# The last expert of a mixture-of-experts layer: sample rows passed ahead in column groups, and the sample's two tiles normalised with the prompt's

## The chip, the cores and the metric

The kernel runs on one core of a Trainium2 chip. The metric is the device time of one execution in microseconds. The kernel before takes 2582.87 us, the median of three runs (2581.14 to 2583.02).

## The reference

One layer of an encoder works on two groups of tokens with shared weights, a prompt of 1024 tokens and a sample of 256, all in f32 with a model width of 1024. The change touches only the end of it, the expert-choice layer and the last layer norm:

```python
gate, idx = lax.top_k(aff.T, cap)          # per expert, cap = 128 (prompt), 32 (sample)
xg = hf[idx]
a = jnp.einsum('ecd,edf->ecf', xg, w1)
b = jnp.einsum('ecd,edf->ecf', xg, w3)
out = jnp.einsum('ecf,efd->ecd', jax.nn.silu(a) * b, w2) * gate[..., None]
y = jnp.zeros_like(hf).at[idx.reshape(-1)].add(out.reshape(-1, D))
...
x = _ln(ALPHA * x + g2 * y, ln2_g, ln2_b)
```

There are 16 experts. Each chooses 128 rows of the prompt and 32 rows of the sample. Then every row of both groups is normalised and stored.

## The kernel before

The tokens are ten tiles of 128 rows, tiles 0 to 7 of the prompt and 8 and 9 of the sample. The engines run programs that are written out by hand; they meet in semaphores, and each engine works in the order in which its instructions stand.

**One expert.** SP loads the weights of an expert as six halves of 2 MB (`load_half`): w1 and w3 for the first four column groups, w1 and w3 for the last four, and two halves of w2. The chosen rows lie turned in `xgT`, 128 columns of the prompt and 32 of the sample side by side. `expert` on PE goes through eight column groups j. For each, `gated_pair` multiplies w1 (m = 0) and w3 (m = 1) with all 160 columns of `xgT` into one of two PSUM buffers `ab_ps` (line 2403). ACT takes the silu of one half (line 1160), DVE multiplies it with the other half into `gT` (`gated_silu`, line 1828). PE may be two groups ahead: group j waits for `gT` of group j - 2. An f32 matmul stands as two records in the trace, so a group is 32 records. After the eighth group PE waits for the last `gT`, runs `sample_product` (line 2410, the sample's rows with w2, 32 columns of the array at a time, four groups of columns side by side) and then `prompt_product` (line 2421, two halves h). DVE scales the results (`sample_out`, line 1834), and POOL adds them to the rows `y_rows` in DRAM by an indirect DMA.

Expert 0 is written apart: the sample's choice is not known yet when it begins, so its eight groups pass only 128 columns, and the sample's rows go through w1 and w3 on their own (`sample_gated`, line 2480): there `xgT` of the sample is the weight side of the array, 32 columns for each of four column groups, and 256 columns of w1 or w3 stream past. The result has its features along the free axis, so it is multiplied, turned by two transposes (`turn_sample_g`, line 2487) and copied into `gT`. Experts 1 to 14 are a loop, and expert 15 is one more call of `expert` with 160 columns.

**The end.** When expert 14 has been added to `y_rows`, SP loads the eight prompt tiles into `y_in`, and they are normalised during expert 15, as if that expert gave them nothing: ACT takes the sum of a tile (`summed`, line 1201) and the sum of squares (`squared`, line 1207), DVE the mean (line 1919), the variance and the centred tile (`centred`, lines 1923 and 1925), POOL the power that gives 1/std (`last_power`, line 913), and DVE the finished tile (`finished`, line 1932), which SP stores. This work is dealt out between the gates of groups 3 to 7. The 128 prompt rows that expert 15 did choose were gathered into `chosen_in`. `chosen_half` adds the expert's result to them (lines 1942 to 1947), and they are normalised on their own (`centre`, line 1682; `spread`, line 1688) and scattered over the stored rows in `out` by POOL (line 928).

The sample has no such shortcut. Its two tiles are loaded (line 705) once expert 15's sample rows have been added (POOL, line 922), and they are normalised last: their means stand on DVE between `centre` and `spread` of the chosen rows, and their centring and finishing behind them, with the last two powers on POOL behind the scatter of line 928. `nth_last` numbers the steps in that order.

## Time and profile before

| | |
|---|---|
| median of three runs | 2582.87 us |
| profiled execution, its own time | 2580.9 us |
| its span, first to last instruction | 2579.1 us |
| PE busy, share of the span | 98% |
| DVE, ACT, POOL busy | 40%, 18%, 15% |
| line 2403 (w1 and w3), share of the chain | 21% |
| mean granted clock of PE | 0.993 |

The span is the time from the first to the last instruction of the profiled execution; 1.8 us lie around it. Times in the trace count from the span's start. The page gives each engine's busy time over the whole span; for an edit at the end the timeline of the last 80 us says more. There, expert 15 begins at 2509.83 us and PE's last product at 2549.75 us.

### The profile page before, as it was taken

The page shows a single profiled execution, that of the slowest core. Times are in us where ns is not written, and L with a number is a line of the kernel's source. Part 1 is how long each engine was busy: PE and PEld are TensorE (multiplying, and loading weights), DVE is VectorE, ACT ScalarE, POOL GpSimd, SP SyncE. Part 2 cuts the span into 40 slices and gives each one's busy share as a digit, 9 for nine tenths or more (in the row PEclk, how much of TensorE's full clock was granted, in tenths as well). Part 3 has the DMA queues.
Part 4 walks back from the last instruction along what each step waited for, and adds up shares of the span by engine and source line. Part 5 has one row for each costly group of instructions (what it writes and reads, how often), then busy time and mean ns, then how long its engine had stood idle before and what let it go on. Part 6 is the DMA issues. An engine that isn't in the chain of part 4 may idle for free.

```text
span 2579.1 us, 33176 instructions
## 1 busy us (share of the span) xinstructions
PE 2518.2 (98%) x13428; PEld 1782.3 (69%) x13428; DVE 1032.5 (40%) x1895; ACT 455.6 (18%) x848; POOL 378.6 (15%) x478
## 2 busy tenths in 40 slices
PE   7999999999999999999999999989999999999997
PEld 3555666677777777777775444667888878888785
DVE  2566777422354544455456467851000000000005
ACT  2334776200111100011102112120000000000003
POOL 2334443000000000000050012021111111111113
PEclk9999999999999999999999999999999999999999
DMA  7004112210111101101011072449777787777875
GB/s 273 25 16 122 39 50 85 64 33 25 33 42 32 41 17 42 49 25 41 25 41 53 17 278 90 163 178 347 270 246 259 240 278 267 248 258 240 278 268 204
DMA packets 228991, 342.08 MB, mean 133 GB/s; under 512 B 7312, under 2 KB 108976, under 8 KB 228896
## 3 DMA queue, kind: packets, MB, share of 16 engines
q1 hardware_dynamic: 220704, 318.27, 36.1%
q0 software_dynamic: 8192, 22.49, 3.4%
q8 instruction: 66, 1.08, 0.2%
q14 instruction: 29, 0.24, 0.0%
HBM read 312.66 MB, written 28.08 MB: 132 GB/s over the span
## 4 chain that ended last, share of the span: by engine, by line
PE 92%; ACT 2%; POOL 2%; DVE 1%; DMA 1%; issue 1%; SPq 1%; DVEq 0%; POOLq 0%; ACTq 0%
PE PS L2180 35%; PE PS L2403 21%; PE PS L2421 9%; PE PS L2084 6%; PE PS L2279 5%; PE PS L2175 4%; PE PS L2410 2%; POOL RT L740 2%; PE PS L2126 2%; ACT RT L971 2%; PE PS L2053 1%; DMA R<-in_w_in_dram 1%; PE PS L2349 1%; PE PS L2136 1%; PE PS L2385 1%
## 5 line engine op out<-in xcount | busy, mean ns | idle before, releaser
L2403 PE MATMUL PS<-RQ,R 128*128 128x160 f32 (+1 forms) x3072 | 423.9, 298 | 0.0
L2403 PEld LDWEIGHTS PS<-RQ,R 128*128 128x128 f32 x3072 | 416.6, 190 | 0.4 <-issue 0.4
L2180 PE MATMUL PS<-R,RW 128*128 128x320 f32 x928 | 255.9, 432 | 0.0
L2180 PE MATMUL PS<-RQ,RT 128*128 128x320 f32 x912 | 250.2, 432 | 0.0
L1828 DVE TENSOR_TENSOR RQ<-RQ,PS 128x160 f32<-128x160 f32 (+1 forms) x128 | 40.8, 319 | 481.3 <-ACT RQ L1160 481.3
L2180 PEld LDWEIGHTS PS<-R,RW 128*128 128x128 f32 x928 | 175.9, 190 | 72.8 <-issue 0.2
L2421 PE MATMUL PS<-R,RQ 128*128 128x512 f32 x512 | 224.4, 596 | 0.5 <-DVE RQ L1828 0.5
L2180 PEld LDWEIGHTS PS<-RQ,RT 128*128 128x128 f32 x912 | 172.9, 190 | 71.6 <-issue 0.2
L724 POOL TENSOR_TENSOR carried<-half 128x1 f32<-128x1 f32 x154 | 52.1, 338 | 893.3 <-DVE RQ L1834 492.3
L2421 PEld LDWEIGHTS PS<-R,RQ 128*128 128x128 f32 x512 | 95.8, 190 | 121.0 <-issue 121.0
L2084 PE MATMUL PS<-R,RW 128*128 128x512 f32 (+1 forms) x480 | 176.4, 525 | 2.3 <-DMA R<-in_w_in_dram 2.3
L1160 ACT ACTIVATE RQ<-PS 128x160 f32<-128x160 f32 (+1 forms) x128 | 38.7, 303 | 735.2 <-PE PS L2403 735.2
L2403 PE MATMUL PS<-RQ,RV 128*128 128x160 f32 (+1 forms) x1024 | 149.9, 300 | 1.9 <-ACT RQ L1171 1.1
L2180 PE MATMUL PS<-R,RT 128*128 128x320 f32 x544 | 150.5, 432 | 0.0
L2403 PEld LDWEIGHTS PS<-RQ,RV 128*128 128x128 f32 x1024 | 143.5, 192 | 9.1 <-issue 7.6
L2084 PEld LDWEIGHTS PS<-R,RW 128*128 128x128 f32 x480 | 90.4, 191 | 78.1 <-issue 71.9
L2180 PEld LDWEIGHTS PS<-R,RT 128*128 128x128 f32 x544 | 103.3, 190 | 42.9
L2279 PE MATMUL PS<-RQ,RC 128*128 128x512 f32 x280 | 124.6, 595 | 2.2 <-ACT RC L1121 2.2
L2180 PE MATMUL PS<-RY,RT 128*128 128x320 f32 x448 | 125.2, 432 | 0.0
L1452 DVE TENSOR_TENSOR RQ<-RQ,PS 128x640 f32<-128x640 f32 (+1 forms) x66 | 52.9, 802 | 180.0 <-PE PS L2180 165.6
L796 POOL MEMSET RC<- 128x1312 f32 x1 | 1.2, 1192 | 836.9 <-DVE RV L1452 836.9
L740 POOL TENSOR_SCALAR RT<-RT,small 128x1024 f32<-128x1024 f32 (+1 forms) x39 | 95.5, 2450 | 134.2 <-DVE small L1294 134.2
(358 smaller groups left out, 3021.0 us busy)
## 6 DMA issues: line engine op xcount, KB each, us to landing
R<-in_e_w_dram SPq DMA_DIRECT2D x80, 2048.0 KB, 10.8
RV<-in_e_w_dram SPq DMA_DIRECT2D x16, 2048.0 KB, 7.9
RW<-in_w_in_dram SPq DMA_DIRECT2D x39, 512.0 KB, 4.1
R<-in_w_ada_dram SPq DMA_DIRECT2D x16, 1024.0 KB, 5.1
RT<-in_p_all_dram SPq DMA_DIRECT2D x30, 256.0 KB, 3.2
RT<-in_w_in_dram SPq DMA_DIRECT2D x13, 512.0 KB, 5.3
RY<-in_x_dram SPq DMA_DIRECT2D x10, 512.0 KB, 3.8
y_rows<-RW SPq DMA_DIRECT2D x10, 512.0 KB, 2.8
```

The lines of the kernel that those rows point to most:

```text
L724: own.did(pool.tensor_tensor(carried[:, at:at + 1], half[:, 0:1], half[:, 1:2], ALU.add))
L740: pool.tensor_scalar(st.prob(0), st.prob(0), inverse[:, 2 * v:2 * v + 1], None, ALU.mult).then_inc(scaled_by_pool, 1)
L971: act.activation(st.prob(u), score_ps[u][:, 0:st.keys], ACT.Exp, bias=small[:, u:u + 1], scale=HD ** -0.5, accum_out=sums[:, 2 * v + u:2 * ...
L1452: add = dve.tensor_tensor(dst, c, src, ALU.add)
L2084: last = pe.matmul(dst, h_tile[s][:, k, :], wz[:, k, lo:lo + n], start=k == 0, stop=k == KD - 1)
L2126: end = pe.transpose(PS[:, bank, b * P:b * P + P], st.prob(u)[:, (b0 + b) * P:(b0 + b + 1) * P], ident[:, :])
L2175: last = pe.matmul(dst, a[:, k, :], b[:, k, :], start=k == 0, stop=k == depth - 1)
L2180: last = pe.matmul(dst[:, h, :], a[:, k, :], b[:, k, HN * h:HN * h + HN], start=k == 0, stop=k == depth - 1)
L2279: last = pe.matmul(y_ps[s][:, 512 * h:512 * h + 512], m_tile[s][:, k, :], (wo_first[:, k, :] if k + 1 < KD else wo_last)[:, 512 * h:512 * ...
L2403: last = pe.matmul(ab_ps[j % 2][:, m, 0:n], w_half[c][:, k, (j % 4) * P:(j % 4 + 1) * P], xgT[:, k, 0:n], start=k == 0, stop=k == KD - 1)
L2410: last = pe.matmul(os_ps[32 * j:32 * j + 32, :], gT[:, k, CAP_P:CAP], w_half[4 + j // 2][:, k, QW * (j % 2):QW * (j % 2) + QW], start=k == ...
L2421: last = pe.matmul(op_ps[h], gT[:, k, 0:CAP_P], w_half[4 + h][:, k, :], start=k == 0, stop=k == KD - 1)
```

## The change

PE's part of expert 15 is written out instead of calling `expert`:

- `sample_pair`, which expert 0 uses too, runs the sample's 32 rows against all of w1 and w3 before the first group. All four halves of w1 and w3 are waited for there.
- The eight groups then pass 128 columns instead of 160. They use the two PSUM buffers in the other order (`ab_of`), since the sample pass writes into the first.
- ACT and DVE make the sample's gated rows while group 0 runs; PE turns them before group 1, into the PSUM bank that the turned rows no longer need (`last_gs_ps`), and DVE copies them into `gT` behind the gate of group 0.
- `sample_product` runs behind group 4 instead of behind group 7, and DVE's `sample_out` stands behind `centred(1)` in group 4's share of the normalising.
- POOL issues the sample's add after two powers instead of seven. SP loads the sample's two tiles before the store of tile 2 instead of tile 6.
- DVE's work on tiles 8 and 9 moves ahead of `chosen_half`. Only the chosen rows are left behind it. `nth_last` goes, since the order is now that of the tiles; POOL's powers for tiles 8 and 9 come before that of the chosen rows.

```diff
@@ -300,11 +300,13 @@
         ab_ps = [PS[:, 3 + s, 0:2 * CAP].rearrange("p (a n) -> p a n", a=2) for s in range(2)]
+        ab_of = lambda e, j: ab_ps[(j + 1) % 2 if isinstance(e, int) and e == NE - 1 else j % 2]
         op_ps = [PS[:, 5 + h, :] for h in range(2)]
         os_ps = PS[:, 7, 0:QW]
 
 
         abs_ps = PS[:, 3, :].rearrange("p (m n) -> p m n", m=2)
+        last_gs_ps = PS[:, 2, 0:QW].rearrange("p (c q n) -> p c q n", c=2, q=4)
         silu_s = RQ[:, 7488:7488 + QW]
...
@@ -699,14 +700,14 @@
             for t in range(PT):
-                if t == PT - 2:
+                if t == 2:
                     sp.wait_ge(out_s_added, 16 * NE)
                     for i in range(PT, TILES):
                         sp.dma_start(y_in[i], y_rows[P * i:P * i + P, :]).then_inc(y_landed[i][0], 16)
                 sp.wait_ge(last_ready, t + 1)
                 sp.dma_start(out[P * t:P * t + P, :], y_in[t]).then_inc(out_stored, 16)
             for t in range(PT, TILES):
-                sp.wait_ge(last_ready, nth_last(t) + 1)
+                sp.wait_ge(last_ready, t + 1)
                 sp.dma_start(out[P * t:P * t + P, :], y_in[t]).then_inc(sample_stored, 16)
...
@@ -916,19 +917,18 @@
             indexed(NE - 1, ((add_idx_s[:, :], idx_q),), out_s_added, 16 * (NE - 1))
-            for i in range(PT - 1):
+            for i in range(2):
                 last_power(i)
             pool.wait_ge(out_s_ready, NE)
             pool.indirect_dma_start(out=y_rows.rearrange("t (q n) -> (t q) n", n=QW), out_offset=bass.IndirectOffsetOnAxis(ap=add_idx_s[:, 0:1], axis=0),
                                     in_=out_s, in_offset=None, compute_op=ALU.add).then_inc(out_s_added, 16)
-            last_power(PT - 1)
-            power2(var3_ready, rstd3_ready, ln_cols(2, 1), PT + 1)
+            for i in range(2, TILES):
+                last_power(i)
+            power2(var3_ready, rstd3_ready, ln_cols(2, 1), TILES + 1)
             pool.wait_ge(out_stored, 16 * PT)
-            pool.wait_ge(last_ready, PT + 1)
+            pool.wait_ge(last_ready, TILES + 1)
             pool.indirect_dma_start(out=out, out_offset=bass.IndirectOffsetOnAxis(ap=add_idx_p[:, 0:1], axis=0),
                                     in_=out_p, in_offset=None).then_inc(chosen_rows_stored, 16)
-            for i in range(PT, TILES):
-                last_power(i)
 
@@ -1157,7 +1157,7 @@
                     act.wait_ge(gT_ready, 8 * e + j - 1)
-                act.activation(silu[j % 2][:, 0:n], ab_ps[j % 2][:, 0, 0:n], ACT.Silu).then_inc(silu_done, 1)
+                act.activation(silu[j % 2][:, 0:n], ab_of(e, j)[:, 0, 0:n], ACT.Silu).then_inc(silu_done, 1)
 
@@ -1206,8 +1206,10 @@
 
+            act.wait_ge(sample_ab_done, 2)
+            act.activation(silu_s, abs_ps[:, 0, :], ACT.Silu).then_inc(sample_silu_done, 1)
             for j in range(KD):
-                silu_of(NE - 1, j, CAP)
+                silu_of(NE - 1, j, CAP_P)
                 if j == 3:
@@ -1825,7 +1827,7 @@
                 dve.wait_ge(silu_done, 8 * e + j + 1)
-                dve.tensor_tensor(gT[:, j, 0:n], silu[j % 2][:, 0:n], ab_ps[j % 2][:, 1, 0:n], ALU.mult).then_inc(gT_ready, 1)
+                dve.tensor_tensor(gT[:, j, 0:n], silu[j % 2][:, 0:n], ab_of(e, j)[:, 1, 0:n], ALU.mult).then_inc(gT_ready, 1)
 
...
@@ -1946,8 +1948,13 @@
 
+            dve.wait_ge(sample_silu_done, 2)
+            dve.tensor_tensor(silu_s, silu_s, abs_ps[:, 1, :], ALU.mult).then_inc(sample_g_ready, 1)
             for j in range(KD):
-                gated_silu(NE - 1, j, CAP)
+                gated_silu(NE - 1, j, CAP_P)
+                if j == 0:
+                    dve.wait_ge(sample_g_turned, 2)
+                    dve.tensor_copy(gT[:, :, CAP_P:CAP].rearrange("p (q c) n -> p c q n", c=2), last_gs_ps).then_inc(sample_gT_ready, 1)
                 if j == 3:
@@ -1955,6 +1962,7 @@
                     centred(1)
+                    sample_out(NE - 1, 3 * NE - 2)
                 elif j == 5:
@@ -1973,11 +1981,16 @@
             centred(6)
-            sample_out(NE - 1, 3 * NE - 2)
             finished(5)
             centred(7)
             finished(6)
+            mean(PT)
             finished(7)
+            mean(PT + 1)
+            for i in range(PT, TILES):
+                centred(i)
+            for i in range(PT, TILES):
+                finished(i)
             chosen_half(0)
@@ -1987,14 +2000,8 @@
             centre(out_p, out_p, cols, ln2g_b)
-            for i in range(PT, TILES):
-                mean(i)
-            dve.wait_ge(rstd3_ready, PT + 1)
+            dve.wait_ge(rstd3_ready, TILES + 1)
             spread(out_p, cols, ln2b_b, last_ready)
-            for i in range(PT, TILES):
-                centred(i)
-            for i in range(PT, TILES):
-                finished(i)
 
@@ -2400,7 +2407,7 @@
                 for k in range(KD):
-                    last = pe.matmul(ab_ps[j % 2][:, m, 0:n], w_half[c][:, k, (j % 4) * P:(j % 4 + 1) * P], xgT[:, k, 0:n],
+                    last = pe.matmul(ab_of(e, j)[:, m, 0:n], w_half[c][:, k, (j % 4) * P:(j % 4 + 1) * P], xgT[:, k, 0:n],
                                      start=k == 0, stop=k == KD - 1)
@@ -2474,6 +2481,9 @@
                 pe.wait_ge(xgT_s_copied, 1)
+                sample_pair()
+
+            def sample_pair():
                 for m in range(2):
@@ -2481,10 +2491,10 @@
 
-            def turn_sample_g():
-                pe.wait_ge(sample_g_ready, 1)
+            def turn_sample_g(count=1, dst=gs_ps):
+                pe.wait_ge(sample_g_ready, count)
                 for c in range(2):
-                    last = pe.transpose(gs_ps[:, c, :, :].rearrange("p q n -> p (q n)"), silu_s[:, P * c:P * c + P], ident[:, :])
+                    last = pe.transpose(dst[:, c, :, :].rearrange("p q n -> p (q n)"), silu_s[:, P * c:P * c + P], ident[:, :])
                 last.then_inc(sample_g_turned, 1)
@@ -2495,7 +2505,30 @@
                 expert(e, True)
-            expert(NE - 1, False)
+            e = NE - 1
+            pe.wait_ge(xgT_p_copied, NE)
+            pe.wait_ge(xgT_s_copied, NE)
+            pe.wait_ge(gT_ready, 8 * e)
+            for c in range(4):
+                pe.wait_ge(expert_half_in[c], 16 * NE)
+            sample_pair()
+            for j in range(KD):
+                if j == 1:
+                    turn_sample_g(2, last_gs_ps)
+                if j >= 2:
+                    pe.wait_ge(gT_ready, 8 * e + j - 1)
+                for m in range(2):
+                    last = gated_pair(e, j, m, CAP_P, False)
+                last.then_inc(ab_done, 1)
+                if j == 4:
+                    pe.wait_ge(out_s_ready, e)
+                    for h in range(2):
+                        pe.wait_ge(expert_half_in[4 + h], 16 * NE)
+                    pe.wait_ge(sample_gT_ready, 2)
+                    sample_product(e)
+            pe.wait_ge(gT_ready, 8 * e + 8)
+            pe.wait_ge(out_p_ready, e)
+            prompt_product(e)
```

**PE, expert 15.** From the loop's end to the end of the program before; `RV` and `R` hold halves of the weights, `RQ` the turned rows and `gT`. A row counts matmuls, not records.

```order
L2403 MATMUL PS<-RQ,R 128x160 x8
L2403 MATMUL PS<-RQ,RV 128x160 x8
L2403 MATMUL PS<-RQ,R 128x160 x72
L2410 MATMUL PS<-R,RQ 32x256 x32
L2421 MATMUL PS<-R,RQ 128x512 x16
```

And now, from the last row of the sample pass on:

```order
L2490 MATMUL PS<-R,RQ 32x256 x34
L2410 MATMUL PS<-RQ,RV 128x128 x8
L2410 MATMUL PS<-RQ,R 128x128 x8
L2497 MATMUL PS<-ident,RQ 128x128 x2
...
L2410 MATMUL PS<-RQ,R 128x128 x24
L2417 MATMUL PS<-R,RQ 32x256 x32
L2410 MATMUL PS<-RQ,R 128x128 x48
L2428 MATMUL PS<-R,RQ 128x512 x16
```

The sample's product with w2 (32x256 x32) has moved from behind the last group to behind group 4, and the passes are 128 wide.

**DVE, from the last two tiles of the prompt to the chosen rows.** Before, the first two `chosen_half` rows (lines 1942, 1945) follow the prompt's last tile:

```order
L1834 SCALAR_TENSOR_TENSOR RQ<-PS,gate_s,RQ 128x256
L1932 SCALAR_TENSOR_TENSOR RW<-RW,small,RY 128x1024
L1923 TENSOR_SCALAR small<-small 128x1
L1925 SCALAR_TENSOR_TENSOR RW<-RW,small,RY 128x1024
L1932 SCALAR_TENSOR_TENSOR RW<-RW,small,RY 128x1024 x2
L1942 SCALAR_TENSOR_TENSOR RQ<-PS,gate_p,RQ 128x512
L1945 TENSOR_TENSOR RQ<-RQ,RY 128x512
```

And now:

```order
L1934 SCALAR_TENSOR_TENSOR RW<-RW,small,RY 128x1024
L1921 TENSOR_SCALAR small<-small 128x1
L1925 TENSOR_SCALAR small<-small 128x1
L1927 SCALAR_TENSOR_TENSOR RC<-RC,small,RY 128x1024
L1925 TENSOR_SCALAR small<-small 128x1
L1927 SCALAR_TENSOR_TENSOR RC<-RC,small,RY 128x1024
L1934 SCALAR_TENSOR_TENSOR RC<-RC,small,RY 128x1024 x2
L1944 SCALAR_TENSOR_TENSOR RQ<-PS,gate_p,RQ 128x512
L1947 TENSOR_TENSOR RQ<-RQ,RY 128x512
```

Four passes over the sample's tiles (`RC`) stand ahead of the chosen rows, and `sample_out` (`gate_s`) has left this stretch.

**POOL, the end.** Before and now; the first row is the prompt's powers, the DMA into `y_rows` the sample's add.

```order
L913 TENSOR_TENSOR small<-small,half 128x1 x7
L922 DMA y_rows<-RQ,add_idx_s 5120x256
L913 TENSOR_TENSOR small<-small,half 128x1
L824 TENSOR_TENSOR small<-small,half 128x1
L928 DMA out_dram<-RQ,add_idx_p 1280x1024
L913 TENSOR_TENSOR small<-small,half 128x1 x2
```

```order
L914 TENSOR_TENSOR small<-small,half 128x1 x2
L923 DMA y_rows<-RQ,add_idx_s 5120x256
L914 TENSOR_TENSOR small<-small,half 128x1 x8
L825 TENSOR_TENSOR small<-small,half 128x1
L930 DMA out_dram<-RQ,add_idx_p 1280x1024
```

The add is issued after two powers, and nothing is left behind the scatter into `out`.

## Rows read from the trace of the kernel before

**Rows 1.** The chain that ended last, from 2380 us: start us, us, what

```profile
2456.21 34.77 PE PS L2403 x256
```

**Rows 2.** Timeline of PE, experts 14 and 15: start us, us, engine, line, operation

```profile
2492.40 3.66 PE L2410 MATMUL PS<-R,RQ 128*32 128x256 f32 x64
2495.99 14.00 PE L2421 MATMUL PS<-R,RQ 128*128 128x512 f32 x32
2509.83 2.34 PE L2403 MATMUL PS<-RQ,RV 128*128 128x160 f32 x16
...
2546.16 3.66 PE L2410 MATMUL PS<-R,RQ 128*32 128x256 f32 x64 [1.39 <-DVE RQ L1828]
```

**Rows 3.** Timeline of PE in expert 0, 128-column passes and sample pass

```profile
1708.92 1.95 PE L2403 MATMUL PS<-RQ,R 128*128 128x128 f32 x16
...
1719.83 7.31 PE L2403 MATMUL PS<-RQ,R 128*128 128x128 f32 x64
...
1736.38 0.41 PE L2480 MATMUL PS<-RV,RQ 128*32 128x256 f32 x2 [0.63 <-DVE RQ L1852]
...
1743.42 3.70 PE L2421 MATMUL PS<-R,RQ 128*128 128x512 f32 x8
1746.96 0.38 PE L2487 MATMUL PS<-ident,RQ 128*128 128x128 f32 x2
```

**Rows 4.** Timeline of all engines at expert 15's first column group's end

```profile
2514.37 0.30 ACT L1160 ACTIVATE RQ<-PS 128x160 f32<-128x160 f32 x1 [21.45 <-PE PS L2403]
2514.71 0.32 DVE L1828 TENSOR_TENSOR RQ<-RQ,PS 128x160 f32<-128x160 f32 x1 [3.93 <-ACT RQ L1160]
```

**Rows 5.** Timeline of DVE in expert 15 and after it

```profile
2536.66 0.31 DVE L1828 TENSOR_TENSOR RQ<-RQ,PS 128x160 f32<-128x160 f32 x1
...
2538.61 0.15 DVE L1923 TENSOR_SCALAR small<-small 128x1 f32<-128x1 f32 x1 [0.38 <-ACT RY L1207]
...
2541.92 0.15 DVE L1923 TENSOR_SCALAR small<-small 128x1 f32<-128x1 f32 x1 [0.47 <-ACT RY L1207]
...
2545.69 0.32 DVE L1828 TENSOR_TENSOR RQ<-RQ,PS 128x160 f32<-128x160 f32 x1
...
2563.79 0.75 DVE L1942 SCALAR_TENSOR_TENSOR RQ<-PS,gate_p,RQ 128x512 f32<-128x512 f32 x1 [4.66 <-PE PS L2421]
...
2566.03 0.15 DVE L1984 COPY carry<-half 128x1 f32<-128x1 f32 x1
```

**Rows 6.** Timeline of DVE and POOL at the very end

```profile
2570.21 1.37 POOL L928 DMA_INDIRECT out_dram<-RQ,add_idx_p  x1 [2.12 <-DVE RQ L1688]
...
2572.38 2.48 DVE L1932 SCALAR_TENSOR_TENSOR RC<-RC,small,RY 128x1024 f32<-128x1024 f32 x2 [0.46 <-POOL small L913]
```

**Rows 7.** DMA issues from 2569 us on: KB each, us from issue to landing

```profile
out_dram<-RC SPq DMA_DIRECT2D x2, 512.0 KB, 2.7
out_dram<-RQ,add_idx_p POOLq DMA_INDIRECT x1, 3.7
```

**Rows 8.** Lines L710 (last stores) and L92 (closing): ns min/median/max, first and last start

```profile
L710 SPq DMA_DIRECT2D out_dram<-RC x2: 332/332/333, 2573.7 to 2574.9; - x2
...
L92 POOLq DRAIN  x1: 8082/8082/8082, 2570.8 to 2570.8; - x1
```

**Rows 9.** DMA issues from 2490 to 2500 us: us to landing

```profile
R<-in_e_w_dram SPq DMA_DIRECT2D x2, 2048.0 KB, 10.7
```

**Rows 10.** DMA issues from 2551 to 2566 us: us to landing

```profile
RC<-y_rows SPq DMA_DIRECT2D x2, 512.0 KB, 4.8
y_rows<-RQ,add_idx_s POOLq DMA_INDIRECT x1, 4.9
```

**Rows 11.** Timeline of PE: two earlier waits of PE and what ran behind them

```profile
231.38 3.33 PE L2126 MATMUL PS<-ident,RY 128*128 128x128 f32 x16 [2.82 <-POOL RY L740]
...
1497.51 6.25 PE L2279 MATMUL PS<-RQ,RC 128*128 128x512 f32 x14 [2.17 <-ACT RC L1121]
```

**Rows 12.** Stretch 231 to 233 us: busy by engine, granted clock, DMA share, GB/s

```profile
231.00:233.00 2.00, 1.62 (x8) 1.65 (x9) 1.60 (x4) 0.43 (x1) 1.92 (x5) 0.50 1.10 347
```

More of the change, by code:

```diff
@@ L316, in build @@
         Y_LOADS = ((0,), (1,), (2, 3), (4, 5), (6, 7), (8, 9))
-        nth_last = lambda i: i if i < PT else i + 1
         mod2_by_feature, mod2_rows_turned = sems("mod2_by_feature mod2_rows_turned")
@@ L910, in last_power @@
             def last_power(i):
-                pool.wait_ge(var3_ready, nth_last(i) + 1)
+                pool.wait_ge(var3_ready, i + 1)
                 rstd = last_cols(i)[:, 3:4]
@@ L1928, in finished @@
             def finished(i):
-                dve.wait_ge(rstd3_ready, nth_last(i) + 1)
+                dve.wait_ge(rstd3_ready, i + 1)
                 dve.wait_ge(y_centred, i + 1)
```

## The prediction

> **What bounds the kernel now.** The chain that ended last is read first: up to expert 15 it is PE without a break, 34.77 us for an expert's 256 records of w1 and w3 [rows 1]. Then the end, by the timelines. PE enters expert 15 at 2509.83 and waits once, 1.39 us, for the last gate, since DVE is busy with the normalising when that gate comes due [rows 2]. DVE runs ahead of PE again later: it waits 4.66 us for the second half of the last product, at 2563.79 [rows 5]. So PE sets the time until there. Behind the chosen rows' statistics, done at 2566.03, comes a tail that ends with the span at 2579.1, 13.07 us on: power, `spread`, then the sample's two tiles and their stores [rows 5 to 8].
>
> A difference of 0.2%, 5.2 us, is about what a measurement of this kernel can tell from no change.
>
> **The change, part by part.** Times are on the span of the profiled execution.
>
> *PE.* The sample pass is the same code as in expert 0: from 1736.38 to the next product at 1743.42, 7.04 us. A 128-column record costs (7.31 - 1.95) / 48 = 0.112 us in expert 0 [rows 3], against 34.77 / 256 = 0.136 us at 160 columns. A group of 32 goes from 4.35 to 3.57 us, and eight groups give back 6.2 us. The two transposes cost at most 0.4 us. PE's work thus grows by 7.04 + 0.4 - 6.2 = 1.2 us. The sample's product with w2, 2495.99 - 2492.40 = 3.59 us [rows 2], stays the same and goes behind group 4.
>
> The sample pass replaces 32 riding columns by 32 stationary ones. The Trainium skill ("TensorEngine Tiling (Array Packing)", "When to Use Tiling") recommends exactly this swap with fourfold column tiling for 32 moving columns, and its table of speedups goes up to 4x. By that the sample's part would fall from 6.2 us to an estimated 1.5, and PE would end 5.5 us earlier than in my sum. The rows of expert 0 say 7.04 us, and I take them.
>
> *PE's waits.* At 2509.83 it now wants all four halves of w1 and w3. The last two are issued before expert 14's sample product at 2492.40 and land 10.7 us later [rows 9], so by 2503.1, with 6.7 us to spare: no cost. The turning before group 1 waits for one silu and one product of 256 columns, which have the 3.57 us of group 0 to hide in. If that cover failed, each 128x160 step costs about 0.3 us [rows 4], so under a microsecond.
>
> *Where DVE stands.* Group 5 now ends at 2509.83 + 7.04 + 0.4 + 3.59 + 6 x 3.57 = 2542.3, where it was 2509.83 + 6 x 4.35 = 2535.9. From a group's end to its gate are 0.2 and 0.34 us [rows 4], so gate 5 starts at 2542.8 instead of 2536.66. Behind it DVE has the same list as before: from gate 5 to gate 7 it took 2545.69 - 2536.66 = 9.03 us, of which 0.38 and 0.47 us were waits for ACT's squares [rows 5]. The groups now come in 3.57 us and DVE is further behind, so the second wait goes; the first stays, and grows a little, because gate 5 is no longer late. I take 8.7 us, between 8.2 (no wait) and 9.0 (both). **Gate 7 starts at 2551.5, not at 2545.69.** PE's groups end at 2549.4, so it waits about 2.5 us for this gate where it waited 1.39, and the last product starts at 2552.0 instead of 2549.75 and ends 14.0 us later, at 2566.0.
>
> *What DVE still has then.* Seven `finished` and five `centred`, tiles 8 and 9 among them. Two such passes in a row take 2.48 us and one 1.28 [rows 6], so each further one 1.20: 12 x 1.20 = 14.4 us. The gate itself and nine operations on one column come to about 0.9 us: the 9.03 us above hold six passes (7.2), 0.85 of waiting, and 0.98 for two gates and six of these. So `chosen_half` starts at 2551.5 + 15.3 = 2566.8, after PE's whole product. Each half takes 2566.03 - 2563.79 = 2.24 us [rows 5], and the statistics are done at **2571.3, 5.3 us later than before**. DVE is now the bound; PE has about 3 us to spare before the second half at 2569.0.
>
> *The tail.* From the statistics to the start of POOL's scatter were 2570.21 - 2566.03 = 4.18 us [rows 5, 6]; the scatter lands 3.7 us after it [rows 7]. The closing is what lay behind the last landing before: last store issued at 2574.9, 2.7 us to landing, so 2577.6, and 1.5 us to the end [rows 7, 8]. Sum 9.4 us instead of 13.07: **3.7 us won**.
>
> *Other queues.* `sample_out` stands on DVE behind `centred(1)` and is done at about 2540.5, so POOL's add lands 4.9 us [rows 10] after some 2541. SP waits for it behind the store of tile 1, which is only due at about 2547.4; nothing is held. The tiles' loads, 4.8 us [rows 10], land near 2553, and DVE asks for tile 8's mean only near 2560. POOL's wait for `sample_out` ends before the third variance is there, near 2545.
>
> *PE's clock.* PE's new wait of 2.5 us lies between one of 2.17 us, behind which 14 records of 512 columns took 6.25 us, full speed, and one of 2.82 us, behind which the granted clock stood at 0.50, the lower level of 1.2 GHz, and 16 records took 3.33 us [rows 11, 12]; at full speed 16 such took 1.95 us [rows 3]. It may fall here too, for some 1.4 us. DVE's backlog hides up to 3 us of that: no cost, but the same 1.4 us would be paid in full if DVE were on time.
>
> **Sum.** +5.3 - 3.7 = **+1.6 us** on the span. The profiled execution was 2580.9 us, 2.0 below the median of the runs, so I add the difference to the median: 2582.87 + 1.6 = 2584.5 us.
>
> **The rivals.**
>
> *Weight loads bound the narrow passes (slower).* If a 128-column record in expert 15 kept its 0.136 us, group 5 would end 6 x 0.78 = 4.7 us later and all behind it with it: +6.3, 2589.2 us. It decides from a record of about 0.130 us on, where the sum passes 5.2 us. The Trainium skill ("TensorE: Matmul & The Clock Gate", "Back-to-back issue gap") says that spacing is set by weight load and matmul together, so a narrower matmul need not shorten in proportion. Against it are 64 records in a row at 0.112 us in expert 0 [rows 3], the same tiles in the same shape. Chance 0.05.
>
> *DVE keeps up and PE ends last.* Then the second half starts when the product ends, 2566.0, and the end is 2566.0 + 2.24 + 9.4 = 2577.6: -1.5, 2581.4 us. It needs DVE's list to be 3 us shorter than the rows make it. Chance 0.11.
>
> *The sample pass is cheap.* If the four column groups side by side brought the sample's part to a quarter of the 6.2 us that it cost as riding columns, the pass would take 1.5 us instead of 7.04 and everything behind it come 5.5 us earlier: -3.9, 2579.0 us, and faster by over 0.2% if another 1.3 us went. The 7.04 us of the same code in expert 0 [rows 3] speak against it. This is the tiling page's case of the Trainium skill, above. Chance 0.04.
>
> *POOL closes late.* POOL's closing drain ran 8.08 us from 2570.8 to 2578.9 [rows 8], and the power that DVE waits for at the end was done at 2572.4 [rows 6]. So POOL may need up to 6.5 us after its last instruction, whatever the stores do. The last one is now the scatter's issue, 1.37 us long [rows 6], from 2571.3 + 4.2 = 2575.5: end at 2576.9 + 6.5 + 0.2 = 2583.6, +4.5, 2587.4 us. For it: the drain ends 1.3 us after the last landing. Against it: it may merely wait for SP. Chance 0.07.
>
> *The clock stays low through the last product.* 14.0 us more, less 3 us of cover: +12.6 with the sum, 2595.5 us. Against it: the mean granted clock of the whole run was 0.993, with the waits of rows 11 in it. Chance 0.03.
>
> **How the numbers follow.** The forecast has 0.70; its own bounds (8.2 to 9.0 in DVE's list, some tenths in the tail) give +1 to +2.2 and stay within 0.2%. Slower by over 0.2%: the weight loads and the low clock, and 0.02 of the late close, which is 0.7 us from that bound: 0.10. Faster by over 0.2%: 0.02 of the cheap pass and 0.01 of PE ending last with more on top: 0.03. Same: the remaining 0.87. The range takes in PE ending last with 0.9 us below it for the spread of the runs, and the late close with as much above it: 2580.5 to 2588.3. That leaves out the cheap pass, the weight loads and the low clock, 0.12, and a little at the edges.
>
> **What would show it.** Right: the sample pass of 7.0 us at 2509.8; groups of 3.57 us; gate 7 near 2551.5; DVE without a long wait from gate 5 to the end, and the first `chosen_half` after PE's last product; the scatter into `out` as the last DMA, some 3.7 us before the closing. Wrong: a DVE wait for the last product as before, groups of 4.3 us, or a closing long after the scatter has landed.

## The result, and the profile of the changed kernel

The changed kernel takes 2588.03 us, the median of 22 runs (2585.00 to 2589.64); the kernel before, run in turn with it on the same chips, 2584.27 us (22 runs, 2581.14 to 2586.61). The ratio is **1.0016, with a 95% interval of 1.0011 to 1.0022**: about 4 us slower, 2.8 to 5.7. The prediction had +1.6 us. The interval excludes no change, and it excludes +1.6. The median lies inside the forecast range, at its upper end, and its difference of 0.16% is under the 0.2% that the prediction took for its bound; the interval reaches just past that.

The profiled execution of the changed kernel has a span of 2586.2 us. The spans can't be compared as they stand: the profile before enters expert 15 at 2509.83 us, that of the changed kernel at 2513.40, and in the other profiles of this study, of either family of kernels, it lies between 2512.6 and 2515.0. That spread comes from stretches that the change doesn't touch, such as the next row, of the records that ran 6.25 us before [rows 11] behind the same wait:

The timeline of PE, changed kernel: start us, us, line, operation.

```profile
1498.39 7.92 PE L2286 MATMUL PS<-RQ,RC 128*128 128x512 f32 x14 [2.17 <-ACT RC L1121]
```

The granted clock was 0.59 there from 1498 to 1500 us; in the profile before it was 1.00 from 1497 to 1499. So all times below that are called **"from entry"** count from PE's entry into expert 15. By that clock the kernel before ends at 2579.1 - 2509.83 = 69.3 us and the changed one at 2586.2 - 2513.40 = 72.8: +3.5 us, close to the 3.8 us between the medians.

PE in expert 15, the timeline:

```profile
2513.40 0.41 PE L2490 MATMUL PS<-RV,RQ 128*32 128x256 f32 x2
...
2520.44 2.05 PE L2410 MATMUL PS<-RQ,RV 128*128 128x128 f32 x16
...
2538.72 3.66 PE L2417 MATMUL PS<-R,RQ 128*32 128x256 f32 x64
2542.31 10.98 PE L2410 MATMUL PS<-RQ,R 128*128 128x128 f32 x96
2555.49 15.70 PE L2428 MATMUL PS<-R,RQ 128*128 128x512 f32 x32 [2.19 <-DVE RQ L1830]
```

The sample pass runs from 2513.40 to 2520.44, 7.04 us as in expert 0 [rows 3]. A narrow record costs 10.98 / 96 = 0.114 us. Groups 5 to 7 stand behind the sample's product in one row without a gap, and PE then waits 2.19 us for the last gate, where it waited 1.39 before [rows 2]. The last product takes 15.70 us where it took 14.0. The granted clock was 0.50 from 2557 to 2559 us, its lower level of 1.2 GHz; in the profile before it was 1.00 all through this product.

DVE, the timeline from the gate of group 6 on:

```profile
2551.19 0.28 DVE L1830 TENSOR_TENSOR RQ<-RQ,PS 128x128 f32<-128x128 f32 x1
...
2555.15 0.28 DVE L1830 TENSOR_TENSOR RQ<-RQ,PS 128x128 f32<-128x128 f32 x1
...
2568.00 2.48 DVE L1934 SCALAR_TENSOR_TENSOR RC<-RC,small,RY 128x1024 f32<-128x1024 f32 x2
2570.39 0.75 DVE L1944 SCALAR_TENSOR_TENSOR RQ<-PS,gate_p,RQ 128x512 f32<-128x512 f32 x1
...
2572.51 0.73 DVE L1944 SCALAR_TENSOR_TENSOR RQ<-PS,gate_p,RQ 128x512 f32<-128x512 f32 x1
...
2574.73 0.15 DVE L1997 COPY carry<-half 128x1 f32<-128x1 f32 x1
...
2576.89 1.28 DVE L1690 SCALAR_TENSOR_TENSOR RQ<-RQ,small,RY 128x1024 f32<-128x1024 f32 x1 [0.51 <-POOL small L825]
```

No row between the last gate and the statistics has a bracket: DVE works through its list, with tiles 8 and 9 now in it, and takes up the second half of the product right behind the first. The wait of 4.66 us for PE [rows 5] is gone, and DVE sets the time. The statistics are done 61.3 us from entry, where it was 2566.03 - 2509.83 = 56.2.

POOL at the end, the timeline:

```profile
2575.26 1.52 POOL L825 TENSOR_TENSOR small<-small,half 128x1 f32<-128x1 f32 x1 [6.77 <-DVE small L2001]
2578.97 1.04 POOL L930 DMA_INDIRECT out_dram<-RQ,add_idx_p  x1 [2.19 <-DVE RQ L1690]
```

DMA issues from 2569 us on: KB each, us from issue to landing:

```profile
out_dram<-RC SPq DMA_DIRECT2D x2, 512.0 KB, 2.7
out_dram<-RQ,add_idx_p POOLq DMA_INDIRECT x1, 3.4
```

The closing, line L92: ns min/median/max, first and last start:

```profile
L92 POOLq DRAIN  x1: 7237/7237/7237, 2578.7 to 2578.7; - x1
...
L92 SPq DRAIN  x1: 13/13/13, 2582.6 to 2582.6; - x1
```

This is where the rest went. The scatter is the last transfer, as predicted; it lands at 2578.97 + 3.4 = 2582.4, and SP, which waits for it, is through at 2582.6. But POOL's drain ends at 2578.7 + 7.24 = 2585.9, and the kernel with it. POOL's last instruction ended at 2580.01, **5.9 us before its drain did**. The same sum in the kernel before starts from POOL's last row there, two powers:

```profile
2571.60 1.27 POOL L913 TENSOR_TENSOR small<-small,half 128x1 f32<-128x1 f32 x2
```

The second power ended at 2571.60 + 1.27 = 2572.87 and the drain at 2578.88, 6.0 us later [rows 8]. The tail from the statistics to the end is 11.5 us, not the 9.4 of the prediction; it was 13.07 before.

### The profile page after: what moved, and what is told of

Read it like the earlier page. It is cut to its first block, busy times and chain, and to the rows that moved or that the text cites. A ratio compares the mean times of both kernels' runs of the same rounds, so it can differ in the third digit from the quotient of the medians.

```text
span 2586.2 us, 33440 instructions
## 1 busy us (share of the span) xinstructions
PE 2524.0 (98%) x13558; PEld 1782.0 (69%) x13558; DVE 1032.2 (40%) x1897; ACT 455.7 (18%) x849; POOL 379.9 (15%) x478
## 4 chain that ended last, share of the span: by engine, by line
PE 91%; ACT 2%; POOL 2%; DVE 2%; DMA 1%; issue 1%; SPq 1%; POOLq 0%; ACTq 0%; DVEq 0%
PE PS L2187 35%; PE PS L2410 21%; PE PS L2428 8%; PE PS L2091 6%; PE PS L2286 5%; PE PS L2182 4%; PE PS L2417 2%; POOL RT L741 2%; PE PS L2133 2%; ACT RT L971 2%; PE PS L2060 1%; DMA R<-in_w_in_dram 1%; PE PS L2356 1%; PE PS L2143 1%; PE PS L2392 1%
## 5 line engine op out<-in xcount | busy, mean ns | idle before, releaser
L2187 PEld LDWEIGHTS PS<-R,RW 128*128 128x128 f32 x928 | 175.9, 190 | 72.8 <-issue 0.2
```

The source lines that it names most:

```text
L2187: last = pe.matmul(dst[:, h, :], a[:, k, :], b[:, k, HN * h:HN * h + HN], start=k == 0, stop=k == depth - 1)
```

## The experiments

Ten kernels, each one step away from a kernel already known. The three that were run ten or eleven times have an interval; the others gave a profile and one time.

### POOL's last instruction 2.6 us later

Theory A is that POOL needs some 6 us after its last instruction, whatever the stores do. In the changed kernel one small POOL operation was put behind the landing of the scatter.

```diff
                                     in_=out_p, in_offset=None).then_inc(chosen_rows_stored, 16)
+            pool.wait_ge(chosen_rows_stored, 16)
+            carrier()
```

> The changed kernel with one more small POOL instruction at its end, which waits until the scatter into out has landed. Counted from the start of expert 15, the kernel before ends at 69.3 us and the changed one at 72.8 us. Theory A (POOL's closing takes 6.0 us after POOL's last instruction, whatever it was): the scatter lands at 69.0, the added instruction ends near 69.4, the program ends near 75.5, 2.7 us later than the changed kernel. Theory B (the closing is tied to the issue of the scatter, some 7.3 us after its start): 72.8, no difference. Theory C (the closing waits for SP and the last landing alone): 72.8, no difference.

Measured: 2590.82 us, end 2589.0 - 2513.56 = 75.4 us from entry. The timeline of POOL:

```profile
2582.60 0.19 POOL L725 TENSOR_TENSOR carried<-half 128x1 f32<-128x1 f32 x1 [2.42 <-DMA out_dram<-RQ,add_idx_p]
```

and the closing, line L92:

```profile
L92 POOLq DRAIN  x1: 6207/6207/6207, 2582.6 to 2582.6; - x1
```

An operation of 0.19 us, behind which nothing is stored, put the end back by 2.6 us. It ended at 2582.79, and the drain 6.0 us later. Theory A holds.

### The chosen rows stored by SP

The scatter is taken from POOL; SP stores the same 128 rows to the first rows of `out` instead, so the rows land in the wrong place while the bytes are the same.

```diff
             sp.wait_ge(sample_stored, 16 * ST)
+            sp.wait_ge(last_ready, TILES + 1)
+            sp.dma_start(out[0:P, :], out_p).then_inc(chosen_rows_stored, 16)
...
-            pool.wait_ge(out_stored, 16 * PT)
-            pool.wait_ge(last_ready, TILES + 1)
-            pool.indirect_dma_start(out=out, out_offset=bass.IndirectOffsetOnAxis(ap=add_idx_p[:, 0:1], axis=0),
-                                    in_=out_p, in_offset=None).then_inc(chosen_rows_stored, 16)
```

> The changed kernel without POOL's scatter into out: SP stores the chosen rows' tile to the first 128 rows of out instead, so the chosen rows end in the wrong places. POOL's last instruction is then the power of the chosen rows, which ends 63.4 us after the start of expert 15. Theory A: POOL's closing ends at 69.4 and the program at about 69.6, 3.2 us earlier than the changed kernel (72.8). Theory C: SP's store is issued at 64.9, lands at 67.6, and the program ends at about 69.1. Theory B has no scatter to count from and gives 69.1 as well.

Measured: 2584.45 us, end 2582.6 - 2513.13 = 69.5 us from entry. The timeline of POOL:

```profile
2574.99 1.52 POOL L827 TENSOR_TENSOR small<-small,half 128x1 f32<-128x1 f32 x1 [6.78 <-DVE small L1999]
```

The closing, line L92:

```profile
L92 POOLq DRAIN  x1: 7450/7450/7450, 2575.0 to 2575.0; - x1
...
L92 SPq DRAIN  x1: 13/13/13, 2580.8 to 2580.8; - x1
```

The ends that were expected lie only 0.5 us apart; the rows tell them apart. SP is through at 2580.8 and waits another 1.6 us for POOL, whose last instruction, the power of 1.52 us from 2574.99, ended 5.9 us before its drain. So the 6 us need no transfer of POOL's own at the end.

### The chosen rows ahead of the finishing of tiles 8 and 9

If the closing follows the scatter's issue, the scatter should go out earlier. Here `finished(8)` and `finished(9)` go behind `spread`, and the counts that SP and POOL wait for are changed to match.

```diff
             for i in range(PT, TILES):
                 centred(i)
-            for i in range(PT, TILES):
-                finished(i)
             chosen_half(0)
...
             spread(out_p, cols, ln2b_b, last_ready)
+            for i in range(PT, TILES):
+                finished(i)
```

> The changed kernel with the two finishing passes of tiles 8 and 9 moved behind the spread of the chosen rows on DVE, so that POOL's scatter is issued earlier. DVE as the bound and theory A together: the statistics of the chosen rows are done 2.4 us earlier, the scatter's issue ends at 64.2 us from the start of expert 15 instead of 66.6, and the program ends at 70.4: 2.4 us before the changed kernel (72.8) and 1.1 us behind the kernel before (69.3), a ratio to before near 1.0005. Theory C: the last landing is tile 9's store at 67.6, the end 69.1. If PE and not DVE were the bound, nothing would come earlier than 72.8.

Measured: 2587.88 us, ratio 1.0017 (1.0007 to 1.0027), no gain over the changed kernel. The statistics came 2.4 us earlier, at 2572.81 - 2513.87 = 58.9 us from entry, and the end only 0.6, at 72.2, where 70.4 was expected. The timeline of POOL:

```profile
2577.06 1.31 POOL L930 DMA_INDIRECT out_dram<-RQ,add_idx_p  x1 [2.19 <-DVE RQ L1690]
```

The DMA issues from 2568 us on:

```profile
out_dram<-RC SPq DMA_DIRECT2D x2, 512.0 KB, 3.5
out_dram<-RQ,add_idx_p POOLq DMA_INDIRECT x1, 5.8
```

The closing, line L92:

```profile
L92 POOLq DRAIN  x1: 9024/9024/9024, 2576.8 to 2576.8; - x1
```

A miss, and a useful one. The drain ended at 2585.8, 7.45 us after POOL's last instruction: theory A alone doesn't give that. What differs is that the scatter shared the DMA engines with the two tile stores and landed after 5.8 us, at 2582.9, 3.0 us ahead of the drain's end. Theory D adds this as a second floor: **the closing ends at the later of 6.0 us after POOL's last instruction and some 3 us after its scatter has landed.**

### The same without the stores of tiles 8 and 9

```diff
-            for t in range(PT, TILES):
-                sp.wait_ge(last_ready, t + 2)
-                sp.dma_start(out[P * t:P * t + P, :], y_in[t]).then_inc(sample_stored, 16)
...
-            sp.wait_ge(sample_stored, 16 * ST)
```

> The kernel chosen_first without the stores of tiles 8 and 9, so the sample's rows of the output are not written. In chosen_first the scatter shared the DMA engines with these stores, landed 5.8 us after its issue instead of 3.4, and POOL's closing ended 7.45 us after POOL's last instruction instead of 6.0. Theory D (the closing ends 6.0 us after POOL's last instruction, or about 3 us after the scatter's landing, whichever is later): the scatter lands after 3.4 to 3.7 us, the closing ends 6.0 us after the last instruction, the program near 70.7 us from the start of expert 15. Theory E (the longer closing comes from something else in that order of DVE's work, the finishing passes beside the scatter's issue): 7.4 us after the last instruction again, the end near 72.1.

Measured: 2588.61 us, end 2586.8 - 2514.99 = 71.8 us from entry. The timeline, one row of PE and one of POOL:

```profile
2557.07 15.70 PE L2424 MATMUL PS<-R,RQ 128*128 128x512 f32 x32 [2.19 <-DVE RQ L1826]
...
2579.29 1.31 POOL L926 DMA_INDIRECT out_dram<-RQ,add_idx_p  x1 [2.19 <-DVE RQ L1686]
```

The closing, line L92:

```profile
L92 POOLq DRAIN  x1: 7507/7507/7507, 2579.1 to 2579.1; - x1
```

With the engines to itself the scatter lands after 3.7 us, and the drain is back at 6.0 us after the last instruction. The end was missed by 1.1 us for another reason: here the last product took 15.70 us, not the 14.00 of the kernel with the chosen rows first, and DVE, whose list is shorter in this order, waited 1.02 us for it.

### Two tests of the second floor

In the first, SP's stores of tiles 8 and 9 of the changed kernel are held until the chosen rows are spread, so that they collide with the scatter; nothing on POOL is touched. In the second, the kernel with the chosen rows first holds them until the scatter has landed, so that they don't.

```diff
             for t in range(PT, TILES):
-                sp.wait_ge(last_ready, t + 1)
+                sp.wait_ge(last_ready, TILES + 1)
```

```diff
+            sp.wait_ge(chosen_rows_stored, 16)
             for t in range(PT, TILES):
                 sp.wait_ge(last_ready, t + 2)
```

> The changed kernel with one edit: SP's stores of tiles 8 and 9 wait for the chosen rows' spread, so that they go out beside POOL's scatter. Times from expert 15's start, where the changed kernel ended at 72.8 and issued its scatter at 65.6. Theory D (POOL's closing ends at the later of 6.0 us after its last instruction and some 3.0 us after its scatter has landed): sharing the DMA engines makes the scatter land after about 5.8 us instead of 3.4, at 71.4; the closing drain ends near 74.3, some 7.7 us after POOL's last instruction, and the kernel ends at about 74.6. Theory E (6.0 us after the last instruction whatever the transfers do, and the 7.45 us of the kernel with the chosen rows first came from elsewhere): the scatter lands as late, but the drain ends near 72.6 and the kernel at 72.8.

> The kernel with the chosen rows first (scatter issued at 63.2 us from expert 15's start, drain 7.45 us after POOL's last instruction, end 72.2), with one edit: SP holds the stores of tiles 8 and 9 until the scatter has landed. Theory D (the closing follows POOL's own scatter): the scatter lands after 3.4 to 3.7 us, POOL's drain ends 6.0 us after its last instruction, at about 70.5, and the end is set by SP's stores, issued at 66.9, landed near 71.2, end about 71.7. Theory F (the closing waits for whatever the DMA engines still carry): the drain ends some 3 us after the tiles' stores, near 74.2, end 74.4. If the clock falls behind the wait for the last gate, all of it moves 1.1 us back.

Measured, the first: 2589.03 us, end 2587.2 - 2513.81 = 73.4 from entry. The timeline of POOL:

```profile
2579.38 1.04 POOL L930 DMA_INDIRECT out_dram<-RQ,add_idx_p  x1 [2.19 <-DVE RQ L1690]
```

The DMA issues from 2568 us on:

```profile
out_dram<-RC SPq DMA_DIRECT2D x2, 512.0 KB, 3.1
out_dram<-RQ,add_idx_p POOLq DMA_INDIRECT x1, 4.6
```

The closing, line L92:

```profile
L92 POOLq DRAIN  x1: 7816/7816/7816, 2579.1 to 2579.1; - x1
```

The scatter landed after 4.6 us, less late than the 5.8 assumed, at 2584.0; the drain ended at 2586.9, 6.5 us after the last instruction and 2.9 after the landing. The second, 2587.18 us, ended 2585.4 - 2514.14 = 71.3 from entry. The timeline of POOL:

```profile
2577.32 1.31 POOL L931 DMA_INDIRECT out_dram<-RQ,add_idx_p  x1 [2.19 <-DVE RQ L1691]
```

The closing, line L92:

```profile
L92 POOLq DRAIN  x1: 7507/7507/7507, 2577.1 to 2577.1; - x1
...
L92 SPq DRAIN  x1: 13/13/13, 2585.2 to 2585.2; - x1
```

Here the drain ended 6.0 us after the last instruction, at 2584.6, although the tiles' stores were still under way; SP, waiting for them, ended last. Both go with theory D, and transfers of SP's queue alone do not hold POOL's closing.

### The sample's tail taken out of the kernel before

What was the tail of the two sample tiles worth, which the change takes off the end? In the kernel before, all that concerns tiles 8 and 9 is left out of the normalising: their loads, sums, squares, powers, centring, finishing and stores.

```diff
             for i in range(PT, TILES):
-                mean(i)
             dve.wait_ge(rstd3_ready, PT + 1)
             spread(out_p, cols, ln2b_b, last_ready)
-            for i in range(PT, TILES):
-                centred(i)
-            for i in range(PT, TILES):
-                finished(i)
...
-            for i in range(PT, TILES):
-                last_power(i)
```

> The kernel before without the normalising and the stores of tiles 8 and 9, whose outputs are not written: what is left behind the last product are the chosen rows and their scatter. It measures what the sample's tail costs in the kernel before. The prediction's sum had 3.7 us for it, so an end at 65.6 us from the start of expert 15 instead of 69.3. Theory A: the scatter's issue ends at 61.75, POOL's closing at 67.75, the program at 67.9, so 1.3 to 1.4 us.

Measured: 2583.53 us, end 2581.7 - 2514.02 = 67.7 us from entry, **1.6 us** earlier than with the tail. The prediction had let 3.7 us go with it. The timeline of POOL, and the closing:

```profile
2574.46 1.04 POOL L922 DMA_INDIRECT out_dram<-RQ,add_idx_p  x1 [2.19 <-DVE RQ L1676]
...
L92 POOLq DRAIN  x1: 7235/7235/7235, 2574.2 to 2574.2; - x1
```

The scatter's issue ended at 2575.50 and the drain at 2581.4, 5.9 us later again.

### The sample pass alone

The sample pass ahead as in the change, tiles 8 and 9 normalised behind the chosen rows as before.

```diff
             finished(6)
-            mean(PT)
             finished(7)
-            mean(PT + 1)
-            for i in range(PT, TILES):
-                centred(i)
-            for i in range(PT, TILES):
-                finished(i)
             chosen_half(0)
...
+            for i in range(PT, TILES):
+                mean(i)
...
             spread(out_p, cols, ln2b_b, last_ready)
+            for i in range(PT, TILES):
+                centred(i)
+            for i in range(PT, TILES):
+                finished(i)
```

> The sample's rows ahead as in the changed kernel, but tiles 8 and 9 are normalised at the end as in the kernel before. DVE then is on time for the last product, and PE is the bound there: product from 42.1 to 56.1 us after the start of expert 15, statistics at 58.3, and the tail of the kernel before, 13.1 us: 71.4 us, 1.4 us before the changed kernel and 2.1 us behind the kernel before. If PE's clock falls in the wait for the last gate, as it did in the profile of the changed kernel (the last product took 15.7 us there), 1.7 us more, since nothing covers it here: 73.1. A rival, that the pass ahead costs PE nothing on the path: 69.3 as before.

Measured: 2586.87 us, ratio 1.0011 (1.0001 to 1.0020); end 2587.6 - 2514.43 = 73.2 us from entry. The timelines of PE and DVE:

```profile
2556.51 15.70 PE L2430 MATMUL PS<-R,RQ 128*128 128x512 f32 x32 [2.19 <-DVE RQ L1832]
...
2566.25 0.73 DVE L1946 SCALAR_TENSOR_TENSOR RQ<-PS,gate_p,RQ 128x512 f32<-128x512 f32 x1
...
2572.25 0.75 DVE L1946 SCALAR_TENSOR_TENSOR RQ<-PS,gate_p,RQ 128x512 f32<-128x512 f32 x1 [3.81 <-PE PS L2430]
...
2574.49 0.15 DVE L1993 COPY carry<-half 128x1 f32<-128x1 f32 x1
```

The statistics came at 60.1 us from entry instead of 56.2: +3.9. Of this 1.7 us is the longer product (15.70 instead of 14.00), which DVE now waits for. The other 2.2 us are PE's own: 1.4 us of more work, where the prediction had 1.2, and 0.8 of longer waiting for the last gate, where it had 1.1.

From here to the changed kernel, moving the tiles makes `chosen_half` start 5.2 us later (51.8 to 57.0 us from entry). DVE's wait for PE takes up 3.9 of these, so the statistics come 1.3 us later still, while the tail falls from 13.1 to 11.5: the end is 0.4 us earlier. But this profile is that of the slowest of the ten runs. With a product of 14.00 us its end would be an estimated 73.2 - 1.7 = 71.5 us from entry, 1.3 before that of the changed kernel, whose DVE hides the longer product. The two intervals overlap and don't tell the kernels apart.

### Half the sample pass

The pass runs over four of the eight blocks of features only, so the sample's product with w1 and w3 is incomplete in expert 15.

```diff
-            sample_pair()
+            sample_pair(KD // 2)
```

> The changed kernel with the sample pass cut to half of its contraction (k below 4 of 8), so that the sample's results are not the reference's. If the pass lies on the path through PE and DVE, everything behind it comes 3.5 us earlier: from the start of expert 15, gate 7 near 38.2 instead of 41.75, statistics near 57.8 instead of 61.3, the end near 69.3 instead of 72.8. A rival, that the loads of the prompt's tiles or DVE's list hold the end regardless of the pass: under 1 us.

Measured: 2583.81 us, end 2582.0 - 2512.64 = 69.4 us from entry. The timelines of PE and DVE:

```profile
2551.28 14.00 PE L2428 MATMUL PS<-R,RQ 128*128 128x512 f32 x32 [2.19 <-DVE RQ L1830]
...
2570.52 0.15 DVE L1997 COPY carry<-half 128x1 f32<-128x1 f32 x1
```

The statistics come 3.4 us earlier than in the changed kernel (57.9 against 61.3), the end too, for 3.5 us of records taken out: the pass lies on the path one for one, although PE waits for DVE behind it. The wait is the same 2.19 us, since the gates move with the pass. And the pass would have to cost half of its 7.04 us for the change to break even.

### A version that keeps the order of before

The runs so far say: leave the sample in its columns, get POOL's last instruction out early, and shorten the wait for the last gate. In the kernel before the means of tiles 8 and 9 go into the second `chosen_half`, their variances ahead of `spread`, both powers ahead of the scatter, and the last gate ahead of `centred(4)`.

```diff
             power2(var3_ready, rstd3_ready, ln_cols(2, 1), PT + 1)
+            for i in range(PT, TILES):
+                last_power(i)
             pool.wait_ge(out_stored, 16 * PT)
...
-            for i in range(PT, TILES):
-                last_power(i)
...
                     mean(5)
+                    gated_silu(NE - 1, 7, CAP)
                     centred(4)
```

> The kernel before with three moves on DVE and POOL: the means of tiles 8 and 9 stand inside the second half of the chosen rows, their variances ahead of spread, and their two powers on POOL ahead of the scatter, so that the scatter is POOL's last instruction; and the gate of group 7 stands ahead of the centring of tile 4. Theory A: POOL's last instruction ends about 1.3 us earlier, and the last product starts 0.5 us earlier, so the end is near 67.6 us from the start of expert 15 instead of 69.3, a ratio to the kernel before of 0.9993 to 0.9995. If the closing follows SP's last store instead: DVE's last pass ends 1.3 us earlier and the end is near 68.0. If both theories are wrong: 69.3.

Measured: 2583.15 us (11 runs) beside 2584.38 for the kernel before (15 runs), ratio 0.9995 (0.9986 to 1.0004). The end is 2581.4 - 2513.23 = 68.2 us from entry, 1.1 earlier than before, where theory A had let 67.6 be expected. The timeline, one row of PE and one of POOL:

```profile
2549.01 3.66 PE L2421 MATMUL PS<-R,RQ 128*32 128x256 f32 x64 [0.84 <-DVE RQ L1828]
...
2573.86 1.31 POOL L930 DMA_INDIRECT out_dram<-RQ,add_idx_p  x1 [0.39 <-issue]
```

The closing, line L92:

```profile
L92 POOLq DRAIN  x1: 7507/7507/7507, 2573.6 to 2573.6; - x1
...
L92 SPq DRAIN  x1: 13/13/13, 2580.8 to 2580.8; - x1
```

PE waits 0.84 us instead of 1.39, POOL's last instruction is the scatter, and POOL and SP now close within 0.3 us of each other. The profile shows the microsecond; the timing can't tell it from nothing. It is the fastest of these that computes all of the result, some 0.2% under the changed kernel by the two ratios.

## Why the prediction was wrong

**PE's work: right.** The pass took 7.04 us, to the hundredth; a narrow record 0.114 us for 0.112. The rival of weight loads that bound the narrow passes falls with that. The rival of a cheap pass does too. By the Trainium skill ("TensorEngine Tiling (Array Packing)", "When to Use Tiling") the pass could have come to an estimated 1.5 us; the rows of both kernels, at 7.04, disagree.

**PE's waits: right.** No wait at the entry or for the turning; 2.19 us for the last gate, forecast 2.5.

**Where DVE stands, and its list: right.** Gate 7 started 41.75 us from entry, forecast 41.67; `chosen_half` at 56.99, forecast 56.97; the statistics at 61.33, forecast 61.47. The rival "DVE keeps up and PE ends last" falls: DVE took up the second half 1.3 us after PE had ended.

**PE's clock: right, and it mattered for nothing here.** The product took 15.70 us behind the wait, 1.7 longer where the prediction had 1.4, and DVE's backlog covered it, as the prediction said. The rival in which the clock stays low through the product falls: that would have been 28 us. In the kernel with the pass alone that cover is gone and the 1.7 us are paid.

**The tail: wrong, and this is the step that failed.** "The closing is what lay behind the last landing before ... and 1.5 us to the end", with its "3.7 us won". The parts, forecast and measured: from the statistics to the scatter's start 4.18 and 4.24 us, its landing 3.7 and 3.4, the closing 1.5 and 3.8. The 1.5 us behind the last landing were a coincidence of the kernel before: its drain hung on POOL's last power, not on the stores. The mechanism that took the place of this step stood among the rivals, as "POOL closes late", at a chance of 0.07 and +4.5 us; measured are 6.0 us for its 6.5, and +3.5. (The 6.5 count from the first of POOL's last two powers; the second ended at 2572.87.) With 6.0 us after POOL's last instruction the sum is 61.33 - 56.20 = +5.1 on the statistics and 11.5 - 13.07 = -1.6 on the tail, +3.5, as measured. The run without the sample's tail shows the same from the other side: what the change takes off the end was worth 1.6 us there, since the rest of it lay beside POOL's closing.

The evidence for that rival had been read, [rows 8]: a drain of 8.08 us from 2570.8, beside a last landing that left it only 1.3 us. What argued against it, that the drain may merely wait for SP, is not settled by the one profile, where the two ended 1.1 us apart. But that profile has more on it, in the closing, line L92:

```profile
L92 DVEq DRAIN  x1: 1993/1993/1993, 2572.9 to 2572.9; - x1
...
L92 SPq DRAIN  x1: 13/13/13, 2577.8 to 2577.8; - x1
```

DVE's drain ended at 2574.9, with DVE's last operation (2572.38 + 2.48) [rows 6], and those of PE and ACT, at 2563.8 and 2570.3, with theirs. None of the three waited for SP, which was through at 2577.8.

**The range: it held, and partly by luck.** The forecast of 2584.5 us stood on 2582.87 for the kernel before, which came out at 2584.27 in the 22 runs. Of the 3.5 us by which the median missed it, 1.4 are this base, and some 2.2 the change (3.8 instead of 1.6). The upper bound of 2588.3 had been drawn from the late close, so the range held because it had taken in that rival, not because the sum was right.

## What to carry to other kernels

A tail is as long as the slowest engine's own closing: count the end of each engine from its last instruction, and don't add a remainder behind the last landing that came out of another order of events. Work on DVE and SP that lies beside POOL's closing costs little at the end: here the tail of two tiles was worth 1.6 us. Moved ahead of the last chosen rows it costs what the engine's waits there can't take up: 1.3 of 5.2 us for the two tiles, from the kernel with the pass alone to the changed one, and nearly all of the two finishing passes, 2.4 of 2.48 us. Before narrow columns are traded for a separate pass, take the pass's cost from a row of the same code: here 7.04 us for 6.2 saved, and the gates behind it moved with it.

## What the runs showed that was not expected

**POOL closes 6.0 us after its last instruction.** In ten of the twelve profiles of this study the drain ended 5.9 to 6.0 us after that instruction, be it a scatter's issue, a power or an operation of 0.19 us. In the other two a scatter that shared the DMA engines landed late, and the drain ended 2.9 and 3.0 us after the landing (7.45 and 6.5 after the instruction). SP's drain took 13 ns in each. The Trainium skill ("VectorE: DVE Perf Modes", "The DRAIN you can't avoid") gives the drains that the runtime puts before and behind a kernel a constant of about 12 ns on all five engines. The drains here carry a line of the kernel itself, L92: SP's is as short, POOL's 7.2 us in the changed kernel is not, so that figure can't be taken for a kernel's own closing. What POOL does in that time isn't shown.

**The same wait, two lengths of product.** Behind the same 2.19 us wait for the last gate, the last product took 15.70 us in six of the nine kernels that pass the sample ahead, and 14.00 in the other three (chosen rows first, with and without the held stores, and half the pass). The granted clock goes with it: in each of the six it was 0.50 for a part of the product, in the other three 1.00 all through. The order of work up to there does not decide it, since the kernel without the tile stores shares that order with the two that have the chosen rows first, and its clock fell. What decides is left open.
